# A hybrid decoder step on one core: in the output projection DVE makes the residual's low parts one tile behind the sums, and ACT scales the memory rows

## The chip, the core and the metric

The kernel runs on one NeuronCore of a Trainium2 chip. The metric is the device time of one execution in microseconds (us); lower is better. The engines are TensorE (PE), VectorE (DVE), ScalarE (ACT), GpSimd (POOL) and SyncE (SP). Each works through its own queue of instructions in program order; semaphores order them against each other. SP issues nearly all transfers from HBM.

## What is computed

One layer of a decoder, for 512 prompt tokens and 8 sample tokens (T = 520 columns in all), model width 1024. The part around the change, from the reference:

```python
def mixer_out(o_lat, pool_y, w_uv, w_out):
    o_mla = jnp.einsum('bthr,rhv->bthv', o_lat, w_uv).reshape(B, T, MLA_WIDTH)
    return jnp.concatenate([o_mla, pool_y], -1) @ w_out

def mem_kv(mem, mem_norm, w_mk, w_mv):
    B = mem.shape[0]
    m = rmsnorm(mem, mem_norm)
    return ((m @ w_mk).reshape(B, N_MEM, MEM_HEADS, MEM_HEAD_DIM),
            (m @ w_mv).reshape(B, N_MEM, MEM_HEADS, MEM_HEAD_DIM))
...
xp = xp + mixer_out(o_lat, py, w_uv[l], w_out[l])
mk, mv = mem_kv(mem_prompt, mem_norm[l], w_mk[l], w_mv[l])
xp = xp + mem_attend(rmsnorm(xp, norm_x[l]), mk, mv, w_xq[l], w_xo[l])
xp = xp + swiglu(rmsnorm(xp, norm_ffn[l]), w_gate[l], w_up[l], w_down[l])
```

Here `mem` has 256 tokens (`N_MEM`) of width 1024. Ahead of it stand the input projection, the causal attention of the prompt and the attention of the sample tokens into their paged cache.

## The kernel before

**Split products.** All large products run in a 4-byte format of TensorE that keeps fewer bits than float32. Each operand is therefore split into a high part (`*_hi`, rounded by an ACT copy) and a low part (`*_lo`, made on DVE as value minus high part), and each block product is three matmuls (`mm3`, L2051 to L2053): high times high, low times high, high times low. A weight tile (1024 x 128, 512 KB) is loaded into one of two raw buffers (`wraw`), ACT makes `whi` in two pieces of 128x512 (`split_w` of ACT, L964) and DVE makes `wlo` in two pieces (`split_w` of DVE, L1465). There are three such pairs of buffers; SP loads a weight tile once the low parts of the tile two before it are made.

**The output projection.** `for n, m in enumerate(OUT_ORDER)` with `OUT_ORDER = [6, 0, 1, 2, 3, 4, 5, 7]` walks over the eight 128-row tiles of the result; the text calls n the place. The columns go in two halves of 260 (`HALF`, f = 0 and 1). The first halves of tiles 0 to 5 were computed earlier, so places 1 to 6 compute only the second half (24 matmuls) and places 0 and 7 both (48). Place n reads weight slot `S_OUT + n`. The engines then do, for each place:

- PE: wait for the weights, then the matmuls. At place 6 (`MT_AT`) it then waits for the scaled memory rows and makes 16 transposes of them (L2458, four for each of `mt` 0 to 3).
- DVE: `split_w(S_OUT + n + 2)`, so the weights are split two places ahead; `add_residual` (L1495), the sum of the bank and `xT` for each half just computed; then the low parts `B_lo` (L1466) of both halves, which are an operand of the next projection. `low` waits for ACT's high part.
- ACT: `split_w(S_OUT + n + 2)`, then `B_hi` (L970) of both halves, each as soon as the sum is there.
- POOL: squares of the sums for the next norm (L860, L861).

**The memory rows.** `m_nat` holds the 256 memory tokens as two blocks of 128x1024 (float32). At place 4 ACT squares them with row sums into `mem_ss` (L1258); DVE makes mean plus epsilon (L1822), ACT the square root (L989). At place 5 DVE makes the reciprocal (L1825) and multiplies both blocks of `m_nat` by it (L1826, L1827), which is what PE's transposes wait for (`("memn",)`). At place 6 ACT and DVE turn the transposed rows into `mT_hi` and `mT_lo`, eight pieces of 128x256 each. They are read only by the memory projections, some 60 us later.

**What follows.** The query projection of the memory attention has slots `S_XQ` to `S_XQ + 7`. Its first tile (m = 0) may start only when `B_lo` of tile 7, the last place, is made, half by half: `split(("xo1", KD - 1, f))`. The order of work on each engine is the order in which the code stands; no planner moves anything.

Of the kernel before, what the change touches and what calls it, by code (L numbers as in the profile page):

```python
# [17 lines left out]
ALU = mybir.AluOpType  # L18
ACT = mybir.ActivationFunctionType
# [3 lines left out]
D = 1024  # L23
KD = D // P
# [4 lines left out]
HALF = [(0, TH), (TH, T)]  # L29
# [15 lines left out]
EPS = 1e-6  # L45
# [5 lines left out]
G_MIX, G_X, G_FFN, G_FIN, G_MEM, G_PS, G_Q, G_KV = 0, 8, 16, 24, 32, 40, 44, 47  # L51
# [16 lines left out]
NFIRST = 6  # L68
OUT_ORDER = [6, 0, 1, 2, 3, 4, 5, 7]
MT_AT = 6  # L70
# [206 lines left out]
ROOTS = ["n1", "nkv", "nq", "mem", "nx", "nf", "nz"]  # L277
# [21 lines left out]
def build(nc, a, consts, outs):  # L299
# [4 lines left out]
    with ctx:  # L304
# [17 lines left out]
        xT = keep("xT", [KD, T])  # L322
# [30 lines left out]
        mem_ss = keep("mem_ss", [4])  # L353
# [12 lines left out]
        B_hi = at("B_hi", [KD, T], F32R, b0)  # L366
        B_lo = at("B_lo", [KD, T], F32R, b0 + KD * RB)
# [96 lines left out]
        m_nat = at("m_nat", [2, D], F32, g0)  # L464
# [47 lines left out]
        def sem(name):  # L512
            return ctx.enter_context(nc.semaphore(name))
# [9 lines left out]
        root = sem("root")  # L523
# [31 lines left out]
        v_used = sem("v_used")  # L555
        vpad_set = sem("vpad_set")
        co_set = sem("co_set")
        mem_sq = sem("mem_sq")
        s_exp, c_exp = sem("s_exp"), sem("c_exp")
        sig_set = sem("sig_set")  # L560
        qcs_set = sem("qcs_set")
# [18 lines left out]
        def gain(row):  # L580
            return gT[:, row:row + 1]
# [372 lines left out]
        def _(act):  # L954
# [32 lines left out]
            def roots(norm, t):  # L987
                after(("ms", norm) if norm in ("nkv", "mem", "nq", "nx") else ("ms", norm, 1))
                act.activation(t, t, ACT.Sqrt).then_inc(root, 1)  # L989
# [263 lines left out]
            for n, m in enumerate(OUT_ORDER):  # L1253
                split_w(S_OUT + n + 2)
                if n == MT_AT - 2:
                    act.wait_ge(mem_in, 32)
                    for t in (0, 1):
                        act.activation(m_sq[:, t, :], m_nat[:, t, :], ACT.Square, accum_out=mem_ss[:, t:t + 1]).then_inc(mem_sq, 1)  # L1258
                for f, (c0, c1) in enumerate(HALF):
                    after(("xo1", m, f))  # L1260
                    high(("xo1", m, f), B_hi[:, m, c0:c1], xT[:, m, c0:c1], gain(G_X + m))
                if n == MT_AT - 2:
                    roots("mem", mem_ss[:, 2:4])
                if n == MT_AT:
                    for k in range(4):
                        b = full(act, ("mt", k))
                        act.activation(mT_hi[:, 2 * k, :], b[:, 0:NMEM], ACT.Copy, scale=gain(G_MEM + 2 * k))
                        high(("mt", k), mT_hi[:, 2 * k + 1, :], b[:, NMEM:2 * NMEM], gain(G_MEM + 2 * k + 1))
# [170 lines left out]
        def _(dve):  # L1439
            steps, splits, vals = [0], [0], [0]  # L1440

            def step(ins):

                steps[0] += 1
                ins.then_inc(dve_step, 1)
                dve.wait_ge(dve_step, steps[0])

            def value(key, ins):
                assert VAL[key] == vals[0], key
                vals[0] += 1  # L1450
                ins.then_inc(val, 1)
# [16 lines left out]
            def low(key, dst, src, high, g=None):  # L1468

                assert SPLIT[key] == splits[0], key  # L1470
                splits[0] += 1
                dve.wait_ge(hi, SPLIT[key] + 1)
                rest(dst, src, high, g).then_inc(lo, 1)

            def split_w(s):
                if s >= NSLOT:
                    return
                for i, (c0, c1) in enumerate(pieces(s)):
                    dve.wait_ge(w_hi, 2 * s + i + 1)
                    rest(wlo[:, s % SPL, c0:c1], wraw[:, s % RAW, c0:c1], whi[:, s % SPL, c0:c1]).then_inc(w_lo, 1)  # L1480
# [9 lines left out]
            def add_residual(key, out_key, m, f):  # L1490

                c0, c1 = HALF[f]
                b = full(dve, key)
                settle()
                ins = dve.tensor_tensor(xT[:, m, c0:c1], b[:, 0:TH], xT[:, m, c0:c1], ALU.add)  # L1495
                value(out_key, ins)
# [312 lines left out]
                return x.unsqueeze(2).to_broadcast([P, NB, n, NH])  # L1809


            split_w(S_OUT + 1)
            for n, m in enumerate(OUT_ORDER):
                split_w(S_OUT + n + 2)
                for f in (0, 1):
                    if f or m >= NFIRST:
                        add_residual(("o", m, f), ("xo1", m, f), m, f)
                for f, (c0, c1) in enumerate(HALF):
                    low(("xo1", m, f), B_lo[:, m, c0:c1], xT[:, m, c0:c1], B_hi[:, m, c0:c1], gain(G_X + m))
                if n == MT_AT - 2:  # L1820
                    dve.wait_ge(mem_sq, 2)
                    value(("ms", "mem"), dve.tensor_scalar(mem_ss[:, 2:4], mem_ss[:, 0:2], 1.0 / D, EPS, ALU.mult, ALU.add))  # L1822
                if n == MT_AT - 1:
                    dve.wait_ge(root, ROOTS.index("mem") + 1)
                    step(dve.reciprocal(mem_ss[:, 2:4], mem_ss[:, 2:4]))  # L1825
                    dve.tensor_scalar(m_nat[:, 0, :], m_nat[:, 0, :], mem_ss[:, 2:3], None, ALU.mult)  # L1826
                    value(("memn",), dve.tensor_scalar(m_nat[:, 1, :], m_nat[:, 1, :], mem_ss[:, 3:4], None, ALU.mult))  # L1827
                if n == MT_AT:
                    for k in range(4):
                        b = full(dve, ("mt", k))  # L1830
                        dve.wait_ge(hi, SPLIT["mt", k] + 1)
                        rest(mT_lo[:, 2 * k, :], b[:, 0:NMEM], mT_hi[:, 2 * k, :], gain(G_MEM + 2 * k))
                        low(("mt", k), mT_lo[:, 2 * k + 1, :], b[:, NMEM:2 * NMEM], mT_hi[:, 2 * k + 1, :],
                            gain(G_MEM + 2 * k + 1))


            def scores_of(g):
# [180 lines left out]
            for t in (0, 2, 4):  # L2018
                n = rows_of(t)
# [5 lines left out]
        def _(pe):  # L2025
# [14 lines left out]
            def after(key):  # L2040
                pe.wait_ge(val, VAL[key] + 1)
# [87 lines left out]
            for m in range(2, 10):  # L2129
# [3 lines left out]
                if m == 2:  # L2133
                    pe.wait_ge(cp_in, 16)
                    b = out(("cp",))
                    n = NB * NST
# [148 lines left out]
            n = NB * NH  # L2285
# [159 lines left out]
            for n, m in enumerate(OUT_ORDER):  # L2445
                weights(S_OUT + n)
                for f, (c0, c1) in enumerate(HALF):
                    if f or m >= NFIRST:
                        if f and n == 0:
                            split(("uvs",))  # L2450
                        tile(("o", m, f), S_OUT + n, A(c0, c1))
                if n == MT_AT:
                    after(("memn",))
                    for k in range(4):
                        b = out(("mt", k))
                        for c in (0, 1):
                            for t in (0, 1):
                                ins = pe.transpose(b[:, (2 * c + t) * P:(2 * c + t + 1) * P],  # L2458
                                                   m_nat[:, t, (2 * k + c) * P:(2 * k + c + 1) * P], ident[:, :])
                        filled(ins, ("mt", k))  # L2460
# [257 lines left out]
```

## Time and profile before

| | us |
|---|---|
| three runs | 882.51, 880.54, 878.08 |
| their median | 880.54 |
| the profiled execution, own time | 878.88 |
| its span in the profile | 877.1 |
| TensorE busy in the span | 800.4 |
| VectorE busy | 494.0 |
| ScalarE busy | 331.9 |
| granted TensorE clock, mean of the span | 0.972 |

The profile is of one execution; its times count from the start of the span. The output projection described above takes from about 231 to 273 us of it. The granted clock is given as a share of full speed: 1.00 is 2.4 GHz, 0.50 is 1.2 GHz, and a value between them is a stretch with some of both. An engine is shown idle with the instruction that ended its wait.

### The profile page before, as it was taken

The page shows a single profiled execution, that of the slowest core. Times are in us where ns is not written, and L with a number is a line of the kernel's source. Part 1 is how long each engine was busy: PE and PEld are TensorE (multiplying, and loading weights), DVE is VectorE, ACT ScalarE, POOL GpSimd, SP SyncE. Part 2 cuts the span into 40 slices and gives each one's busy share as a digit, 9 for nine tenths or more (in the row PEclk, how much of TensorE's full clock was granted, in tenths as well). Part 3 has the DMA queues.
Part 4 walks back from the last instruction along what each step waited for, and adds up shares of the span by engine and source line. Part 5 has one row for each costly group of instructions (what it writes and reads, how often), then busy time and mean ns, then how long its engine had stood idle before and what let it go on. Part 6 is the DMA issues. An engine that isn't in the chain of part 4 may idle for free.

```text
span 877.1 us, 16001 instructions
## 1 busy us (share of the span) xinstructions
PE 800.4 (91%) x6463; PEld 764.3 (87%) x6463; DVE 494.0 (56%) x1073; ACT 331.9 (38%) x730; POOL 115.7 (13%) x161
## 2 busy tenths in 40 slices
PE   5989998778979996699899899999999999999994
PEld 4979987655869996698799899999999999999994
DVE  5578465668575477665356565556665554322322
ACT  5313676612263323455333333333333332222312
POOL 0366103030172111000044000000000000000000
PEclk9999997999989999799999999999999999999997
DMA  7412336060575667954423143332333332332312
GB/s 217 131 50 79 91 99 264 1 263 26 169 264 187 217 176 232 319 168 129 138 80 90 56 116 94 97 92 82 92 97 97 96 98 85 115 90 85 90 43 98
DMA packets 141408, 109.94 MB, mean 125 GB/s; under 512 B 8983, under 2 KB 133872, under 8 KB 138255
## 3 DMA queue, kind: packets, MB, share of 16 engines
q1 hardware_dynamic: 134471, 90.32, 33.7%
q0 software_dynamic: 3104, 14.68, 5.2%
q10 hardware_dynamic: 3760, 3.92, 1.3%
q8 instruction: 51, 0.84, 0.4%
q14 instruction: 22, 0.18, 0.1%
HBM read 103.93 MB, written 5.20 MB: 124 GB/s over the span
## 4 chain that ended last, share of the span: by engine, by line
PE 62%; DMA 4%; DVE 2%; ACT 1%; issue 1%; ACTq 0%; SPq 0%; DVEq 0%
PE ps L2051 19%; PE ps L2052 19%; PE ps L2053 19%; DMA wraw<-in_w_mk_dram 2%; DMA wraw<-in_w_mv_dram 1%; PE ps L2555 1%; PE ps L2510 1%; PE ps L2512 1%; PE ps L2511 1%; DMA kv_slot<-in_cache_mem_v_dram 1%; PE ps L2630 0%; PE ps L2458 0%; DVE wlo L1465 0%; DVE rstd L1488 0%; DVE prod L1845 0%
## 5 line engine op out<-in xcount | busy, mean ns | idle before, releaser
L2051 PE MATMUL ps<-B_hi,whi 128*128 128x260 f32 x992 | 282.2, 284 | 9.3 <-DVE wlo L1465 3.7
L2052 PE MATMUL ps<-B_lo,whi 128*128 128x260 f32 x992 | 280.7, 283 | 0.0
L2053 PE MATMUL ps<-B_hi,wlo 128*128 128x260 f32 x992 | 280.2, 283 | 0.0
L1465 DVE TENSOR_TENSOR wlo<-wraw,whi 128x512 fp32r<-128x512 f32 (+1 forms) x262 | 178.6, 724 | 168.4 <-ACT whi L964 165.6
L964 ACT ACTIVATE whi<-wraw 128x512 fp32r<-128x512 f32 (+1 forms) x262 | 147.5, 613 | 209.5 <-PE ps L2053 157.7
L2051 PEld LDWEIGHTS ps<-B_hi,whi 128*128 128x128 f32 x992 | 187.5, 189 | 10.6 <-issue 7.9
L2052 PEld LDWEIGHTS ps<-B_lo,whi 128*128 128x128 f32 x992 | 187.7, 189 | 0.1
L2053 PEld LDWEIGHTS ps<-B_hi,wlo 128*128 128x128 f32 x992 | 187.6, 189 | 0.0
L2052 PE MATMUL ps<-h_lo,whi 128*128 128x260 f32 x352 | 99.7, 283 | 0.0
L2051 PE MATMUL ps<-h_hi,whi 128*128 128x260 f32 x352 | 99.4, 282 | 0.0
L2053 PE MATMUL ps<-h_hi,wlo 128*128 128x260 f32 x352 | 99.4, 282 | 0.0
L2051 PE MATMUL ps<-A_hi,whi 128*128 128x260 f32 x264 | 78.0, 296 | 4.6 <-DVE A_lo L1465 2.1
L2053 PE MATMUL ps<-A_hi,wlo 128*128 128x260 f32 x264 | 76.4, 289 | 0.5 <-issue 0.4
L2052 PE MATMUL ps<-A_lo,whi 128*128 128x260 f32 x264 | 76.2, 289 | 0.0
L2051 PEld LDWEIGHTS ps<-h_hi,whi 128*128 128x128 f32 x352 | 66.3, 188 | 0.0
L2053 PEld LDWEIGHTS ps<-h_hi,wlo 128*128 128x128 f32 x352 | 66.3, 188 | 0.0
L2052 PEld LDWEIGHTS ps<-h_lo,whi 128*128 128x128 f32 x352 | 66.2, 188 | 0.0
L2051 PEld LDWEIGHTS ps<-A_hi,whi 128*128 128x128 f32 x264 | 51.6, 196 | 7.8 <-issue 4.7
L2053 PEld LDWEIGHTS ps<-A_hi,wlo 128*128 128x128 f32 x264 | 51.5, 195 | 0.6 <-issue 0.6
L2052 PEld LDWEIGHTS ps<-A_lo,whi 128*128 128x128 f32 x264 | 51.6, 195 | 0.1
L1495 DVE TENSOR_TENSOR xT<-ps,xT 128x260 f32<-128x260 f32 x48 | 20.4, 426 | 45.4 <-PE ps L2053 39.2
L970 ACT ACTIVATE h_hi<-hv 128x260 fp32r<-128x260 f32 x44 | 18.6, 423 | 71.0 <-DVE hv L1983 71.0
(413 smaller groups left out, 1230.4 us busy)
## 6 DMA issues: line engine op xcount, KB each, us to landing
wraw<-in_w_gate_dram SPq DMA_DIRECT2D x22, 512.0 KB, 3.9
wraw<-in_w_up_dram SPq DMA_DIRECT2D x22, 512.0 KB, 3.8
kv_slot<-in_cache_mem_k_dram SPq DMA_DIRECT2D x8, 1024.0 KB, 8.6
kv_slot<-in_cache_mem_v_dram SPq DMA_DIRECT2D x8, 1024.0 KB, 6.9
wraw<-in_w_down_dram SPq DMA_DIRECT2D x16, 512.0 KB, 3.6
wraw<-in_w_out_dram SPq DMA_DIRECT2D x14, 512.0 KB, 4.0
wraw<-in_w_in_dram SPq DMA_DIRECT2D x9, 512.0 KB, 4.0
wraw<-in_w_xq_dram SPq DMA_DIRECT2D x8, 512.0 KB, 6.3
```

The costliest lines, as they stand in the source:

```text
L964: act.activation(whi[:, s % SPL, c0:c1], wraw[:, s % RAW, c0:c1], ACT.Copy).then_inc(w_hi, 1)
L970: act.activation(dst, src, ACT.Copy, scale=scale).then_inc(hi, 1)
L1465: return dve.tensor_tensor(dst, src, high.bitcast(F32), ALU.subtract)
L1495: ins = dve.tensor_tensor(xT[:, m, c0:c1], b[:, 0:TH], xT[:, m, c0:c1], ALU.add)
L2051: pe.matmul(dst, left[0], right[0], start=first, stop=False)
L2052: pe.matmul(dst, left[0], right[1], start=False, stop=False)
L2053: return pe.matmul(dst, left[1], right[0], start=False, stop=last)
L2510: pe.matmul(dst, left[0], right[0], start=first, stop=False, skip_group_check=True)
L2511: pe.matmul(dst, left[0], right[1], start=False, stop=False, skip_group_check=True)
L2512: ins = pe.matmul(dst, left[1], right[0], start=False, stop=last, skip_group_check=True)
L2555: ins = pe.matmul(accO[h * SQ:(h + 1) * SQ, 0:MD], Pv_pad[:, c:c + SQ], values_b[:, m2, h * MD:(h + 1) * MD], start=(b == 0 and m2 == 0), ...
```

## The change

Three things are changed, all between places 0 and 7 of the output projection.

- DVE makes `B_lo` of a place one place later, after the sum of the next place. The low parts of place 6 (tile 5) come still later, at place 7 behind the weight split, and those of place 7 after the loop.
- The multiplications of `m_nat` go from DVE to ACT, as two copies with a scale for each row, behind the high parts of place 5. DVE makes only the reciprocal. PE's transposes wait for a new semaphore.
- DVE's eight pieces of `mT_lo` move from place 6 (behind its sum and low parts, ahead of the split of `S_XQ + 1`) to place 7, behind the split of `S_XQ + 1` and the low parts of tile 5, and ahead of the two sums of place 7.

```diff
@@ ACT, loop over OUT_ORDER
                 if n == MT_AT - 2:
                     roots("mem", mem_ss[:, 2:4])
+                if n == MT_AT - 1:
+                    after(("memn",))
+                    for t in (0, 1):
+                        act.activation(m_nat[:, t, :], m_nat[:, t, :], ACT.Copy, scale=mem_ss[:, 2 + t:3 + t]).then_inc(mem_scaled, 1)
                 if n == MT_AT:
                     for k in range(4):
                         b = full(act, ("mt", k))
@@ DVE
+            def residual_low(m):
+                for f, (c0, c1) in enumerate(HALF):
+                    low(("xo1", m, f), B_lo[:, m, c0:c1], xT[:, m, c0:c1], B_hi[:, m, c0:c1], gain(G_X + m))
+
             split_w(S_OUT + 1)
             for n, m in enumerate(OUT_ORDER):
                 split_w(S_OUT + n + 2)
-                for f in (0, 1):
-                    if f or m >= NFIRST:
-                        add_residual(("o", m, f), ("xo1", m, f), m, f)
-                for f, (c0, c1) in enumerate(HALF):
-                    low(("xo1", m, f), B_lo[:, m, c0:c1], xT[:, m, c0:c1], B_hi[:, m, c0:c1], gain(G_X + m))
-                if n == MT_AT - 2:
-                    dve.wait_ge(mem_sq, 2)
-                    value(("ms", "mem"), dve.tensor_scalar(mem_ss[:, 2:4], mem_ss[:, 0:2], 1.0 / D, EPS, ALU.mult, ALU.add))
-                if n == MT_AT - 1:
-                    dve.wait_ge(root, ROOTS.index("mem") + 1)
-                    step(dve.reciprocal(mem_ss[:, 2:4], mem_ss[:, 2:4]))
-                    dve.tensor_scalar(m_nat[:, 0, :], m_nat[:, 0, :], mem_ss[:, 2:3], None, ALU.mult)
-                    value(("memn",), dve.tensor_scalar(m_nat[:, 1, :], m_nat[:, 1, :], mem_ss[:, 3:4], None, ALU.mult))
-                if n == MT_AT:
+                if n == MT_AT + 1:
+                    residual_low(OUT_ORDER[n - 1])
                     for k in range(4):
                         b = full(dve, ("mt", k))
                         dve.wait_ge(hi, SPLIT["mt", k] + 1)
                         rest(mT_lo[:, 2 * k, :], b[:, 0:NMEM], mT_hi[:, 2 * k, :], gain(G_MEM + 2 * k))
                         low(("mt", k), mT_lo[:, 2 * k + 1, :], b[:, NMEM:2 * NMEM], mT_hi[:, 2 * k + 1, :],
                             gain(G_MEM + 2 * k + 1))
+                for f in (0, 1):
+                    if f or m >= NFIRST:
+                        add_residual(("o", m, f), ("xo1", m, f), m, f)
+                if n == MT_AT - 1:
+                    dve.wait_ge(root, ROOTS.index("mem") + 1)
+                    value(("memn",), dve.reciprocal(mem_ss[:, 2:4], mem_ss[:, 2:4]))
+                if 0 < n <= MT_AT:
+                    residual_low(OUT_ORDER[n - 1])
+                if n == MT_AT - 2:
+                    dve.wait_ge(mem_sq, 2)
+                    value(("ms", "mem"), dve.tensor_scalar(mem_ss[:, 2:4], mem_ss[:, 0:2], 1.0 / D, EPS, ALU.mult, ALU.add))
+            residual_low(OUT_ORDER[KD - 1])
@@ PE, loop over OUT_ORDER
                 if n == MT_AT:
-                    after(("memn",))
+                    pe.wait_ge(mem_scaled, 2)
```

DVE's queue from the reciprocal of place 5 to the last low parts of place 7, as it was (`xT` rows are the sums, `wlo` rows the weight splits):

```order
L1825 RECIPROCAL mem_ss<-mem_ss 128x2
L1826 TENSOR_SCALAR m_nat<-m_nat,mem_ss 128x1024
L1827 TENSOR_SCALAR m_nat<-m_nat,mem_ss 128x1024
L1465 TENSOR_TENSOR wlo<-wraw,whi 128x512 x2
L1495 TENSOR_TENSOR xT<-ps,xT 128x260
L1466 SCALAR_TENSOR_TENSOR B_lo<-xT,gT,B_hi 128x260 x2
L1466 SCALAR_TENSOR_TENSOR mT_lo<-ps,gT,mT_hi 128x256 x8
L1465 TENSOR_TENSOR wlo<-wraw,whi 128x512 x2
L1495 TENSOR_TENSOR xT<-ps,xT 128x260 x2
L1466 SCALAR_TENSOR_TENSOR B_lo<-xT,gT,B_hi 128x260 x2
```

The same piece of DVE's queue now (the code's lines stand four to eight further down):

```order
L1836 RECIPROCAL mem_ss<-mem_ss 128x2
L1470 SCALAR_TENSOR_TENSOR B_lo<-xT,gT,B_hi 128x260 x2
L1469 TENSOR_TENSOR wlo<-wraw,whi 128x512 x2
L1499 TENSOR_TENSOR xT<-ps,xT 128x260
L1470 SCALAR_TENSOR_TENSOR B_lo<-xT,gT,B_hi 128x260 x2
L1469 TENSOR_TENSOR wlo<-wraw,whi 128x512 x2
L1470 SCALAR_TENSOR_TENSOR B_lo<-xT,gT,B_hi 128x260 x2
L1470 SCALAR_TENSOR_TENSOR mT_lo<-ps,gT,mT_hi 128x256 x8
L1499 TENSOR_TENSOR xT<-ps,xT 128x260 x2
L1470 SCALAR_TENSOR_TENSOR B_lo<-xT,gT,B_hi 128x260 x2
```

The two `m_nat` rows are gone, and the eight `mT_lo` rows with a pair of `B_lo` now stand between the last weight split and the two sums of place 7, where before nothing stood.

ACT's queue over places 5 and 6, as a difference (with `-` as it was, with `+` as it is):

```order
 L964 ACTIVATE whi<-wraw 128x512 x2
 L970 ACTIVATE B_hi<-xT,gT 128x260 x2
-L964 ACTIVATE whi<-wraw 128x512 x2
-L970 ACTIVATE B_hi<-xT,gT 128x260 x2
-L1267 ACTIVATE mT_hi<-ps,gT 128x256
+L1267 ACTIVATE m_nat<-m_nat,mem_ss 128x1024 x2
+L964 ACTIVATE whi<-wraw 128x512 x2
+L970 ACTIVATE B_hi<-xT,gT 128x260 x2
+L1271 ACTIVATE mT_hi<-ps,gT 128x256
```

Two instructions of 128x1024 stand on ACT ahead of the high parts of weight slot `S_XQ`, and so ahead of everything that follows there.

## Rows read from the trace of the kernel before

**Rows 1.** The page: span, TensorE's busy tenths in 40 slices, chain by engine.

```profile
span 877.1 us, 16001 instructions
...
PE   5989998778979996699899899999999999999994
...
PE 62%; DMA 4%; DVE 2%; ACT 1%; issue 1%; ACTq 0%; SPq 0%; DVEq 0%
```

**Rows 2.** Timeline of PE: start us, us, engine, line, what, count, [idle before, releaser].

```profile
253.27 0.39 PE L2051 MATMUL ps<-A_hi,whi 128*128 128x260 f32 x1 [1.78 <-DVE wlo L1465]
...
262.62 3.67 PE L2458 MATMUL ps<-ident,m_nat 128*128 128x128 f32 x16 [4.69 <-DVE m_nat L1827]
...
273.59 0.36 PE L2051 MATMUL ps<-B_hi,whi 128*128 128x260 f32 x1 [0.96 <-issue]
...
279.40 0.95 PE L2479 MATMUL ps<-ones,acc 128*128 128x1 f32 x8
```

**Rows 3.** Windows: stretch, length, busy PE PEld DVE ACT POOL, PEclk, DMA share, GB/s.

```profile
253.20:254.20 1.00, 0.93 (x6) 0.93 (x7) 0.36 (x2) 1.00 (x3) 0.50 (x1) 0.81 1.13 332
...
262.00:264.00 2.00, 1.38 (x7) 1.38 (x8) 2.00 (x3) 0.00 (x0) 1.09 (x2) 0.50 0.04 8
...
267.00:268.00 1.00, 1.00 (x8) 1.00 (x8) 1.00 (x4) 1.00 (x5) 0.00 (x0) 0.77 0.00 0
...
273.00:274.00 1.00, 0.41 (x3) 0.45 (x4) 0.82 (x3) 0.51 (x1) 0.73 (x1) 1.00 1.07 131
```

**Rows 4.** Timeline of DVE, place 1 and places 5 to 7.

```profile
240.69 0.42 DVE L1495 TENSOR_TENSOR xT<-ps,xT 128x260 f32<-128x260 f32 x1
...
257.61 1.29 DVE L1465 TENSOR_TENSOR wlo<-wraw,whi 128x512 fp32r<-128x512 f32 x2 [0.79 <-ACT whi L964]
258.82 0.42 DVE L1495 TENSOR_TENSOR xT<-ps,xT 128x260 f32<-128x260 f32 x1
...
260.51 1.03 DVE L1826 TENSOR_SCALAR m_nat<-m_nat,mem_ss 128x1024 f32<-128x1024 f32 x1
...
262.49 1.83 DVE L1465 TENSOR_TENSOR wlo<-wraw,whi 128x512 fp32r<-128x512 f32 x2
264.24 0.41 DVE L1495 TENSOR_TENSOR xT<-ps,xT 128x260 f32<-128x260 f32 x1
...
266.03 3.23 DVE L1466 SCALAR_TENSOR_TENSOR mT_lo<-ps,gT,mT_hi 128x256 fp32r<-128x256 f32 x8 [0.21 <-ACT mT_hi L970]
269.17 1.29 DVE L1465 TENSOR_TENSOR wlo<-wraw,whi 128x512 fp32r<-128x512 f32 x2
270.37 0.43 DVE L1495 TENSOR_TENSOR xT<-ps,xT 128x260 f32<-128x260 f32 x1
272.66 0.43 DVE L1495 TENSOR_TENSOR xT<-ps,xT 128x260 f32<-128x260 f32 x1 [1.86 <-PE ps L2053]
273.00 0.48 DVE L1466 SCALAR_TENSOR_TENSOR B_lo<-xT,gT,B_hi 128x260 fp32r<-128x260 f32 x1
```

**Rows 5.** Timeline of ACT, place 2 and places 4 to 7.

```profile
241.56 1.14 ACT L964 ACTIVATE whi<-wraw 128x512 fp32r<-128x512 f32 x2
...
251.16 1.15 ACT L964 ACTIVATE whi<-wraw 128x512 fp32r<-128x512 f32 x2 [1.98 <-DMA wraw<-in_w_out_dram]
...
256.85 0.20 ACT L989 ACTIVATE mem_ss<-mem_ss 128x2 f32<-128x2 f32 x1 [0.34 <-DVE mem_ss L1822]
256.95 1.14 ACT L964 ACTIVATE whi<-wraw 128x512 fp32r<-128x512 f32 x2
...
259.69 1.14 ACT L964 ACTIVATE whi<-wraw 128x512 fp32r<-128x512 f32 x2
...
264.69 0.51 ACT L970 ACTIVATE B_hi<-xT,gT 128x260 fp32r<-128x260 f32 x1 [3.46 <-DVE xT L1495]
...
267.96 1.20 ACT L964 ACTIVATE whi<-wraw 128x512 fp32r<-128x512 f32 x2
```

**Rows 6.** ACT in 234 to 276 us by line and shape: busy us, mean ns.

```profile
L1258 ACT ACTIVATE m_sq<-m_nat 128x1024 f32<-128x1024 f32 x2 | 2.1, 1048 | 0.0
```

More of the change, by code:

```diff
@@ L557, in build @@
         co_set = sem("co_set")
-        mem_sq = sem("mem_sq")
+        mem_sq, mem_scaled = sem("mem_sq"), sem("mem_scaled")
         s_exp, c_exp = sem("s_exp"), sem("c_exp")
```

## The prediction

> **What bounds the kernel now.** I read the page first. The chain that ended last is made of TensorE work for 62% of the span, and of hardly anything else [rows 1]. So a change matters only where it lengthens or shortens a time in which PE stands still, or PE's clock. Then I read PE's timeline over the output projection: the reader is to look at the brackets. PE stands three times. It waits 1.78 us ahead of place 6, for the low parts of weight slot S_OUT + 6. It waits 4.69 us ahead of the transposes, from 257.93 to 262.62, for DVE's scaled memory rows. And it waits 0.96 us, from 272.63 to 273.59, ahead of the first query tile [rows 2]. The last is called "issue", but the code has a wait there for B_lo of tile 7, and DVE starts that at 273.00 and needs 0.48 [rows 4]; 0.11 after its end PE starts.
>
> The windows give the clock. It was at its full 2.4 GHz until PE had stood for 1.78 us, fell to 1.2 GHz in 253.2 to 254.2 (mean 0.81), was low in 262 to 264 (0.50) and came back in 267 to 268 (0.77). After the 0.96 us stop it held: 1.00 in 273 to 274 [rows 3]. What a fall costs: the 24 matmuls of place 6 took from 253.27 to 257.93, 4.66 us, most of it at the low clock. The 48 of the first query tile took from 273.59 to 279.40 at full clock, so 24 take 2.90 [rows 2]. One fall costs 1.76 us.
>
> **The change, part by part.**
>
> *Places 0 to 4, low parts one place behind: 0.* DVE's sum of place 1 starts at 240.69; ACT's high part of it comes next, then ACT's split of the next weights at 241.56 [rows 4, 5], and DVE can start its own split only about 0.65 us later (257.61 against ACT's 256.95, [rows 4, 5]), at 242.2. That loop, sum, high part, whi, wlo, is left as it is; the B_lo pair lies in its shade in either order. It would be worth something only where ACT isn't the late one, and the place that did stop PE was late by a transfer: ACT waited 1.98 us for the weights of slot S_OUT + 6 [rows 5]. If the cover were gone, the price would be the stall of a B_lo pair behind ACT, a few tenths of a us for each place, and PE has its weights one place ahead anyway.
>
> *Place 4, the root: 0.34 earlier.* DVE's mean for the memory rows no longer stands behind B_lo of its own place, which waited for ACT. ACT waited 0.34 for it [rows 5]; that goes. All of ACT's and DVE's work of place 5 moves up by 0.34: whi at 256.6, wlo at 257.27, the sum at 258.48, the second high part done with its slot on ACT at 259.35 (where 259.69 stood, [rows 5]).
>
> *The scaling on ACT: transposes 1.0 earlier.* The trace has no ACT copy of 128x1024 with a scale per row. The nearest rows are the squares of the same shape, 1048 ns each [rows 6], and 1.03 us on DVE [rows 4]. A copy of 512 elements goes at a pitch of about 0.55 (two in 1.14, [rows 5]), so 1024 at twice that at most, 1.1. I take 1.15 each with 0.1 of overlap, so 2.2 for both, with 1.9 and 2.4 as bounds. They run from 259.35 to 261.55, and PE may start at 261.6 and not at 262.62. The two DVE instructions that are gone (2.05 us from 260.51) free DVE at a time when it then has to wait for ACT.
> The Trainium skill, page "ScalarE: Activation LUTs", section "Rules for kernel authors", says to use VectorE and not ScalarE for a multiplication, and the section "What ACT_TABLE_LOAD costs" gives 186 ns + 0.833 ns an element, and 93 ns more for a per-row operand: 1.13 us by an estimate from the page, so that ACT would be 0.1 us slower on each block than the DVE row. By that rule alone the move would lose 0.2 us.
> What decides here is the place in the queue: ACT can start 1.2 us earlier than DVE did (259.35 against 260.51).
>
> *What the copies push back on ACT.* The split of slot S_XQ stood at 259.69 and now starts at 261.45. Its DVE half starts 0.65 later, at 262.1, where it started at 262.49 [rows 4]. It took 1.83 there and 1.29 elsewhere. With 1.3 the sum of place 6 starts at 263.3, with 1.83 at 263.9; it was at 264.24. I take 263.3, since POOL's squares should be done by then, with 263.9 as the bound.
> POOL was busy for 1.09 us in the slow one's window and not at all in 267 to 268 [rows 3]. The Trainium skill, page "SBUF — State Buffer", section "SBUF: two separate sides", says that DVE with two SBUF inputs and GpSimd shut each other out for whole instructions; the pair of 1.83 beside the pair of 1.29 agrees with it.
>
> *Place 6 on ACT.* From B_hi at 264.69 to the split of S_XQ + 1 at 267.96 there were 3.27 us: the high part, eight mT_hi [rows 5]. The same chain now starts 0.94 earlier, so that split starts at 267.05, and DVE's at 267.7. Meanwhile DVE has finished B_lo of tile 4 by about 264.5 and stands for some 3 us: mT_lo, which filled this hole before (3.23 us from 266.03, [rows 4]), is now queued behind the split that it waits for.
>
> *Place 7 on DVE: this is the cost.* Behind the split (1.20 to the next start, 269.17 to 270.37) come B_lo of tile 5 (two at 0.4), mT_lo (8 in 3.14, from 266.03 to 269.17) and only then the sums [rows 4]:
> 267.7 + 1.2 + 0.8 + 3.14 = 272.85 for the sum of the first half, which could have gone at 270.37 before. Its end at 273.3 lets ACT make B_hi (0.51, [rows 5]), to 273.8; B_lo follows at 273.85, and PE starts 0.59 after that start, as it did (273.00 to 273.59): 274.45. Before: 273.59. So PE starts the query projection 0.85 later, or 1.45 later with the bound of 263.9. Behind this B_lo nothing else is queued that PE needs sooner. SP's next transfers wait for PE's end of place 7, not for DVE, so they go out no later than they did.
>
> *PE between them.* PE finishes place 7 earlier than at 272.63, by 1.0 if the clock returns as much earlier as the work does, by about 0.5 if it returns at the same time as before. It then stands from about 271.9 to 274.45, 2.3 to 2.9 us in place of 0.96. The nearest rows: after 1.78 the clock fell, after 0.96 it held. So I expect it to fall near the start of the query projection: 1.76 us more.
>
> **Sum:** 0.85 + 1.76 = 2.6 us longer. From 273.6 to 329 us PE is 9 tenths busy in each slice [rows 1], and the transfers behind it are issued when it ends, so a late start is carried through and not taken up. The profiled execution took 878.88, 1.66 under the median of the three runs; all four together have a mean of 880.0. I set the sum on that: 882.6.
>
> **The rivals.**
>
> 1. *The clock holds.* DVE is late as worked out, but the stop of 2.3 to 2.9 us doesn't bring the clock down, or the stop falls so that half of it counts. For it: only one stop of a like length is in the rows, and it stands just above 1.78. Against: it is longer than that one. Time: 0.85 to 1.45 more, 881.2.
> 2. *The other side: the earlier transposes carry through.* It decides at one point: DVE must have the mT_lo done by the end of place 7 on PE, so by about 271.9 and not 272.85, with B_hi not waited for. That needs ACT's queue to be 1 us quicker than I count, for instance copies at 0.9 each and a high part of place 6 that finds its sum ready. Then 1.0 is won, and with a clock that comes back as much earlier as one fall costs, 1.0 + 1.76 = 2.8: 877.2 to 879.0. A win over 0.5% isn't there even then.
> 3. *Nothing to see.* The two ends meet: DVE is late by only what the transposes won, and the clock holds: 880.0. Also the case that the order on DVE plays no part.
> 4. *The fall costs double.* After the stop of 4.69 us the clock was low in 262 to 264 and returned only in 267 to 268, so through more than the 3.67 us of transposes. If the first query tile is run low for that long, it is 2 x 1.76 + 1.45 = 5.0 more: 885.0.
>
> **How the numbers follow.** Chances: forecast 0.47, rival 1 0.20, rival 2 0.14, rival 3 0.11, rival 4 0.08. The four known executions lie between 878.1 and 882.5, so 2.2 to either side of any case. 0.5% is 4.4 us, about what a measurement can tell here. From the forecast and its neighbours the range goes down to rival 2's middle and up past rival 4's: 878.0 to 886.5. More than 0.5% faster needs rival 2 at its best and luck in the runs: 0.05. More than 0.5% slower is rival 4, and a part of the forecast: 0.12. The rest, 0.83, is within 0.5%.
>
> **What the profile after would show.** Right: the transposes start 0.7 to 1.2 us earlier against the wait ahead of place 6; mT_lo begins behind the split of S_XQ + 1; the first sum of place 7 starts with no idle time in front of it and later than PE's end of that half; PE stands 2 us or more ahead of the first query tile, and the windows after show a clock below 1.00. Wrong: DVE waits for PE ahead of the sums of place 7, as in [rows 4] (1.86). The copies at more than 1.3 us each would make the forecast too low, and a weight slot S_OUT + 6 that lands earlier would shift all of it, since it would take the 1.78 us stop away and hold the clock.

## The result, and the profile after

The changed kernel takes 884.55 us (median of 20 runs) against 881.22 for the kernel before (20 runs): the medians are 3.3 us apart. The ratio is 1.0048, with a 95% interval from 1.0026 to 1.0069: 0.48% or 4.2 us slower. One slow run of each kernel, of 2704 and of 921 us, is left out of the ratio. The kernels were run against each other once more later (e10 below): 1.0026, interval 1.0001 to 1.0051. The profiled execution has a span of 881.6 us, before 877.1 [rows 1].

PE's timeline after, the four places of [rows 2]; the columns are those of [rows 2]:

```profile
253.02 0.39 PE L2059 MATMUL ps<-A_hi,whi 128*128 128x260 f32 x1 [1.76 <-DVE wlo L1469]
...
261.04 3.34 PE L2466 MATMUL ps<-ident,m_nat 128*128 128x128 f32 x16 [3.35 <-ACT m_nat L1267]
...
274.16 0.56 PE L2059 MATMUL ps<-B_hi,whi 128*128 128x260 f32 x1 [4.02 <-issue]
...
281.50 0.95 PE L2487 MATMUL ps<-ones,acc 128*128 128x1 f32 x8
```

The first stop is as it was. The second is 1.3 us shorter: the transposes start 8.02 us behind place 6 and not 9.35. The third has grown from 0.96 to 4.02. And the first query tile took 7.34 us from its start to the narrow matmuls behind it, where it took 5.81. A measure that I use below for all kernels is **the stretch**, from PE's first matmul of place 6 to the narrow matmuls behind the first query tile: 26.13 before, 28.48 after, 2.35 longer.

The windows of PE's clock after (PEclk is the number behind the busy times of the five engines, the third from the end; compare [rows 3]):

```profile
253.20:254.20 1.00, 1.00 (x8) 1.00 (x9) 1.00 (x3) 1.00 (x4) 0.73 (x1) 0.73 1.16 386
...
262.00:264.00 2.00, 2.00 (x12) 2.00 (x10) 2.00 (x5) 1.22 (x5) 0.68 (x1) 0.52 0.04 8
264.00:266.00 2.00, 2.00 (x19) 2.00 (x18) 0.34 (x1) 2.00 (x7) 0.87 (x2) 1.00 0.00 0
...
270.00:272.00 2.00, 0.14 (x2) 0.00 (x0) 2.00 (x7) 0.00 (x0) 0.00 (x0) 1.00 0.41 61
...
273.00:274.00 1.00, 0.00 (x0) 0.00 (x0) 0.86 (x2) 0.97 (x2) 0.79 (x2) 1.00 0.98 393
274.00:275.00 1.00, 0.84 (x4) 0.87 (x5) 0.91 (x2) 0.06 (x1) 0.92 (x2) 0.57 0.95 333
275.00:276.00 1.00, 1.00 (x6) 1.00 (x6) 0.00 (x0) 0.00 (x0) 0.92 (x2) 0.50 1.30 387
276.00:278.00 2.00, 2.00 (x13) 2.00 (x12) 0.33 (x1) 0.99 (x2) 0.79 (x2) 0.61 1.02 398
```

The clock was back at about 263.9, some 3.5 us sooner than before (0.77 in 267 to 268, [rows 3], so about 267.5). With the earlier transposes, that let PE finish place 7 at 270.14; then it stood. The clock was still full in 273 to 274. It was low for nearly all of 274 to 275 (0.57), so it fell just as PE started again at 274.16, and it came back within 276 to 278 (0.61). For about 3.4 of its 7.34 us the first query tile ran at 1.2 GHz, through 14 of its 48 matmuls.

DVE after, places 5 to 7, against [rows 4]:

```profile
256.73 1.29 DVE L1469 TENSOR_TENSOR wlo<-wraw,whi 128x512 fp32r<-128x512 f32 x2 [1.64 <-ACT whi L964]
257.94 0.42 DVE L1499 TENSOR_TENSOR xT<-ps,xT 128x260 f32<-128x260 f32 x1
258.28 0.15 DVE L1836 RECIPROCAL mem_ss<-mem_ss 128x2 f32<-128x2 f32 x1
...
261.54 1.30 DVE L1469 TENSOR_TENSOR wlo<-wraw,whi 128x512 fp32r<-128x512 f32 x2 [1.96 <-ACT whi L964]
262.76 0.42 DVE L1499 TENSOR_TENSOR xT<-ps,xT 128x260 f32<-128x260 f32 x1
...
267.20 1.29 DVE L1469 TENSOR_TENSOR wlo<-wraw,whi 128x512 fp32r<-128x512 f32 x2 [2.86 <-ACT whi L964]
268.41 0.89 DVE L1470 SCALAR_TENSOR_TENSOR B_lo<-xT,gT,B_hi 128x260 fp32r<-128x260 f32 x2
269.21 3.22 DVE L1470 SCALAR_TENSOR_TENSOR mT_lo<-ps,gT,mT_hi 128x256 fp32r<-128x256 f32 x8
272.56 0.95 DVE L1499 TENSOR_TENSOR xT<-ps,xT 128x260 f32<-128x260 f32 x2
273.57 1.37 DVE L1470 SCALAR_TENSOR_TENSOR B_lo<-xT,gT,B_hi 128x260 fp32r<-128x260 f32 x2
```

DVE stands 2.86 us for the split of S_XQ + 1 (267.20) and then works with hardly a gap (0.13 us) through B_lo of tile 5, mT_lo and the two sums. The sums start at 272.56, 2.4 us after PE is done with place 7. Before, the second sum was the one that waited for PE (1.86, [rows 4]). Now PE waits for it.

ACT after, the same places, against [rows 5]:

```profile
255.97 0.20 ACT L989 ACTIVATE mem_ss<-mem_ss 128x2 f32<-128x2 f32 x1
256.08 1.14 ACT L964 ACTIVATE whi<-wraw 128x512 fp32r<-128x512 f32 x2
...
258.81 2.17 ACT L1267 ACTIVATE m_nat<-m_nat,mem_ss 128x1024 f32<-128x1024 f32 x2
260.89 1.13 ACT L964 ACTIVATE whi<-wraw 128x512 fp32r<-128x512 f32 x2
...
266.48 1.20 ACT L964 ACTIVATE whi<-wraw 128x512 fp32r<-128x512 f32 x2
273.02 1.03 ACT L970 ACTIVATE B_hi<-xT,gT 128x260 fp32r<-128x260 f32 x2 [5.34 <-DVE xT L1499]
```

The root has no wait in front of it any more. The two copies take 2.17 us together. PE starts the query tile 0.59 us after DVE starts B_lo of tile 7 (273.57 and 274.16), as it did before (273.00 and 273.59).

### The profile page after: what moved, and what is told of

It is laid out like the page before. It is cut to its first block, busy times and chain, and to the rows that moved or that the text cites. A ratio compares the mean times of both kernels' runs of the same rounds, so it can differ in the third digit from the quotient of the medians.

```text
span 881.6 us, 16001 instructions
## 1 busy us (share of the span) xinstructions
PE 803.9 (91%) x6463; PEld 768.1 (87%) x6463; DVE 492.3 (56%) x1071; ACT 333.7 (38%) x732; POOL 114.9 (13%) x161
## 4 chain that ended last, share of the span: by engine, by line
PE 64%; DMA 4%; DVE 4%; ACT 2%; issue 2%; ACTq 0%; SPq 0%; DVEq 0%
PE ps L2059 20%; PE ps L2061 20%; PE ps L2060 20%; DMA wraw<-in_w_mk_dram 2%; DVE wlo L1469 1%; DMA wraw<-in_w_mv_dram 1%; PE ps L2423 1%; PE ps L2563 1%; DMA wraw<-in_w_out_dram 1%; PE ps L2518 1%; PE ps L2520 1%; PE ps L2519 1%; DMA kv_slot<-in_cache_mem_v_dram 1%; ACT whi L964 1%; PE ps L2638 0%
## 5 line engine op out<-in xcount | busy, mean ns | idle before, releaser
L2061 PEld LDWEIGHTS ps<-B_hi,wlo 128*128 128x128 f32 x992 | 189.6, 191 | 0.0
```

Of the source, the lines that this page charges most:

```text
L2061: return pe.matmul(dst, left[1], right[0], start=False, stop=last)
```

## The experiments

All stretches in one table; "stop 2" is PE's wait ahead of the transposes, "stop 3" that ahead of the first query tile, "tile" from there to the narrow matmuls; the text also calls PE's wait ahead of place 6 "stop 1". Times in us. The ratio is that to the kernel before, with its 95% interval. It comes from 8 to 20 runs of the kernel named and 13 to 35 of the kernel before, run beside it. "Filled" means that PE worked there.

| kernel | stop 2 | stop 3 | tile | stretch | ratio |
|---|---|---|---|---|---|
| before | 4.69 | 0.96 | 5.81 | 26.13 | |
| changed | 3.35 | 4.02 | 7.34 | 28.48 | 1.0048 (1.0026 to 1.0069) |
| e1 changed, stop filled | 4.75 | filled | 5.82 | 26.83 | 1.0028 (0.9996 to 1.0060) |
| e2 before, mT_lo moved | 6.22 | 2.08 | 5.82 | 27.38 | 1.0014 (0.9989 to 1.0038) |
| e3 changed, mT_lo back | 4.74 | 1.07 | 5.81 | 24.12 | 0.9992 (0.9969 to 1.0015) |
| e4 before, scaling on ACT | 5.71 | 0.96 | 5.81 | 25.97 | 0.9977 (0.9952 to 1.0001) |
| e5 changed, scaling on DVE | 4.43 | 4.83 | 7.12 | 28.80 | 1.0026 (0.9999 to 1.0053) |
| e6 e3, low part early | 3.44 | 1.35 | 5.81 | 24.36 | 1.0004 (0.9977 to 1.0032) |
| e7 transposes last, ACT scales | 3.47 | 0 | 5.89 | 23.59 | 0.9995 (0.9970 to 1.0020) |
| e8 transposes last | 2.98 | 0 | 6.44 | 23.06 | 0.9949 (0.9923 to 0.9976) |
| e9 e8, rows early | 0 | 2.39 | 5.81 | 21.22 | 0.9955 (0.9927 to 0.9983) |
| e10 changed again | 4.84 | 3.94 | 7.33 | 28.41 | 1.0026 (1.0001 to 1.0051) |
| e11 before again | 5.67 | 0.96 | 5.81 | 26.02 | 1.0010 (0.9981 to 1.0039) |
| e12 e9, split behind sums | 0 | 0.85 | 5.82 | 19.57 | 0.9924 (0.9897 to 0.9950) |

The intervals of e1 to e7 all hold 1.0000, so of the single parts of the change only the stretch tells, from one profile each; e8, e9 and e12 are faster beyond their intervals.

**e1: the stop filled.**

```diff
@@ PE, end of place 7 of the changed kernel
+                if n == MT_AT + 1:
+                    weights(S_XQ)
+                    split(("xo1", 0, 1))
+                    for i in range(32):
+                        pe.matmul(accO[:, 0:TH], whi[:, S_XQ % SPL, 0:P], B_hi[:, 0, 0:TH], start=True, stop=True)
```

> The changed kernel, with 32 matmuls of 128x260 added on PE between the end of place 7 and the first query tile; they write a bank that nobody reads then, so they add no result. I measure the stretch from PE's first matmul of place 6 to the eight narrow matmuls behind the first query tile: 26.13 us before (253.27 to 279.40), 28.48 changed (253.02 to 281.50). Theory (DVE late, then the clock falls): the stop of 4.02 us ahead of the first query tile is filled, the clock stays at 1.00, the 48 matmuls of that tile take 5.8 us and not 7.3, and the stretch is 27.0; it does not go back to 26.1, since DVE is still late. Rival (the slow first query tile has another cause, a transfer or the low parts): it still takes 7.3 and the stretch stays at 28.5.

PE's timeline of e1, the added matmuls and the first of the query tile:

```profile
270.49 4.00 PE L2464 MATMUL ps<-B_hi,whi 128*128 128x260 f32 x32
274.46 0.36 PE L2059 MATMUL ps<-B_hi,whi 128*128 128x260 f32 x1
```

The query tile starts 21.01 us behind place 6, as in the changed kernel (21.14), and 0.59 us after DVE's B_lo of tile 7 (273.87), so it is DVE that it waits for and not the added matmuls. But the clock stays at 1.00, and the tile takes 5.82 and not 7.34. So 1.5 us of the 2.35 is the low clock that follows the stop, and that is shown, not only argued.

**e2: mT_lo alone moved, in the kernel before.**

```diff
@@ DVE
                 split_w(S_OUT + n + 2)
+                if n == MT_AT + 1:
+                    for k in range(4):
...
                 for f in (0, 1):
                     if f or m >= NFIRST:
                         add_residual(("o", m, f), ("xo1", m, f), m, f)
...
-                if n == MT_AT:
-                    for k in range(4):
...
```

> The kernel before, with one thing alone: DVE's eight mT_lo pieces go from place 6 to place 7, behind the split of S_XQ + 1 and ahead of the two sums. Theory (this move is the cost): the first query tile starts about 1.0 us later than before, after a stop of 2.0 us; if the clock falls the stretch is 28.6, if it holds 27.1 (before 26.13). Rival (the copies on ACT or the low parts one place behind are the cost): the stretch stays at 26.1.

```profile
274.47 0.36 PE L2051 MATMUL ps<-B_hi,whi 128*128 128x260 f32 x1 [2.08 <-issue]
```

The stop is 2.08 (expected 2.0), the stretch 27.38 (expected 27.1 with a clock that holds, and it held). The tile starts 21.56 us behind place 6, 1.24 later than before. The move by itself makes the stop.

**e3: mT_lo back, in the changed kernel, and with it the low parts of tile 5.**

```diff
@@ DVE
-                if n == MT_AT + 1:
-                    residual_low(OUT_ORDER[n - 1])
-                    for k in range(4):
...
                 if 0 < n <= MT_AT:
                     residual_low(OUT_ORDER[n - 1])
+                if n == MT_AT:
+                    residual_low(OUT_ORDER[n])
+                    for k in range(4):
...
```

> The changed kernel, with the mT_lo pieces and the low parts of tile 5 back at place 6, behind the sum; the copies on ACT and the low parts one place behind in places 1 to 5 stay. Theory: the transposes' early start is now carried through, the stop ahead of the first query tile is about 1 us again, no fall of the clock; the stretch is 23.9 us (PE's place 7 ended 17.1 after place 6 began in the changed kernel, plus 0.96, plus 5.8), total 4.6 us under the changed kernel. Rival (the low parts one place behind, or the copies, are the cost): 28 or more.

```profile
273.27 0.36 PE L2059 MATMUL ps<-B_hi,whi 128*128 128x260 f32 x1 [1.07 <-issue]
```

The stop is 1.07 again and the stretch 24.12 (expected 23.9), 4.36 under the changed kernel and 2.0 under the one before. With the low parts still one place behind in places 1 to 5 and the copies still on ACT, nothing of the loss is left in the stretch. The total, 0.9992, isn't told from the kernel before. In front of the sums of place 7 the changed kernel has 0.80 us of B_lo of tile 5 beside the 3.35 us of mT_lo; what that pair costs by itself was not run.

**e4 and e5: the copies on ACT alone, and the change without them.** e4 is the kernel before with the copies on ACT; e5 the changed kernel with the scaling back on DVE.

```diff
@@ e4, ACT of the kernel before (DVE keeps only the reciprocal, PE waits for mem_scaled)
+                if n == MT_AT - 1:
+                    after(("memn",))
+                    for t in (0, 1):
+                        act.activation(m_nat[:, t, :], m_nat[:, t, :], ACT.Copy, scale=mem_ss[:, 2 + t:3 + t]).then_inc(mem_scaled, 1)
@@ e5, DVE of the changed kernel (ACT's copies are gone, PE waits for memn)
-                    value(("memn",), dve.reciprocal(mem_ss[:, 2:4], mem_ss[:, 2:4]))
+                    step(dve.reciprocal(mem_ss[:, 2:4], mem_ss[:, 2:4]))
+                    dve.tensor_scalar(m_nat[:, 0, :], m_nat[:, 0, :], mem_ss[:, 2:3], None, ALU.mult)
+                    value(("memn",), dve.tensor_scalar(m_nat[:, 1, :], m_nat[:, 1, :], mem_ss[:, 3:4], None, ALU.mult))
```

> The kernel before, with only the scaling of the memory rows moved to ACT. Theory: transposes about 0.7 us earlier against place 6 (the 0.34 us of the root is not won here), the stretch 24.0 to 25.5 by when the clock returns, so 0.6 to 2 us shorter than before. Rival (ACT's queue can't bear two more copies): the split of S_XQ is late, the first query tile starts no earlier, the stretch is 26.1 or more.

> The changed kernel with the scaling back on DVE, at place 5 behind the reciprocal and ahead of the low parts of tile 3; low parts one place behind and mT_lo at place 7 as changed. The stretch, from PE's first matmul of place 6 to the narrow matmuls behind the first query tile, is 26.13 us before and 28.48 changed. Theory (DVE's queue at place 7 is the cost, the copies on ACT are not): the first query tile starts 20.5 to 21.5 us behind place 6 (before 20.3, changed 21.1) after a stop over 2 us, and the stretch is 27 to 28.5 by whether the clock falls. Rival (the two copies on ACT are the cost): the stretch is about 26.

PE's timeline of e5:

```profile
263.16 3.57 PE L2464 MATMUL ps<-ident,m_nat 128*128 128x128 f32 x16 [4.43 <-DVE m_nat L1834]
...
277.27 0.56 PE L2057 MATMUL ps<-B_hi,whi 128*128 128x260 f32 x1 [4.83 <-issue]
```

e4 fell short of what I expected: the transposes start 8.85 behind place 6 (0.5 sooner than in the first profile of before, no sooner than the 8.81 in its second, e11), the transposes and place 7 took 0.34 longer at the clock they were granted, and the stretch is 25.97, within 0.2 of before and outside the 24.0 to 25.5 expected. The copies on ACT cost nothing and by themselves win next to nothing. e5 (the rows above) is as bad as the whole change: the tile starts 21.68 behind place 6 after a stop of 4.83, and the stretch is 28.80; both lie 0.2 to 0.3 above what I expected. The copies on ACT aren't the cost.

e5 also shows where the earlier transposes come from. DVE does the scaling there, and the transposes start 7.57 us behind place 6 (e5's place 6 starts at 255.59), sooner than with the copies on ACT (8.02). With the low parts one place behind, DVE can scale right behind its sum; that alone brings the transposes forward (mT_lo, which e5 moves too, comes behind them).

**e6: the low part of tile 7's first half between the sums, on top of e3.**

```diff
@@ DVE, in the loop of the two sums
                         add_residual(("o", m, f), ("xo1", m, f), m, f)
+                        if n == KD - 1:
+                            c0, c1 = HALF[f]
+                            low(("xo1", m, f), B_lo[:, m, c0:c1], xT[:, m, c0:c1], B_hi[:, m, c0:c1], gain(G_X + m))
```

> The changed kernel with mT_lo and the low parts of tile 5 back at place 6, and the low part of tile 7's first half made between the two sums of place 7. Theory (the last stop is DVE's B_lo of the first half, queued behind the second sum): the stop of about 1 us ahead of the first query tile goes, and the stretch, 24.12 with mT_lo back alone, is 23.2. Rival (the stop is PE's own start-up between groups): it stays near 1 us and the stretch at 24.1.

DVE's timeline of e6 at place 7; PE finished the place at 271.16:

```profile
269.73 1.28 DVE L1469 TENSOR_TENSOR wlo<-wraw,whi 128x512 fp32r<-128x512 f32 x2
270.93 0.41 DVE L1499 TENSOR_TENSOR xT<-ps,xT 128x260 f32<-128x260 f32 x1
271.92 0.49 DVE L1470 SCALAR_TENSOR_TENSOR B_lo<-xT,gT,B_hi 128x260 fp32r<-128x260 f32 x1 [0.58 <-ACT B_hi L970]
272.55 0.43 DVE L1499 TENSOR_TENSOR xT<-ps,xT 128x260 f32<-128x260 f32 x1
```

My theory fell. The rival's numbers are nearer (1 us and 24.1 against 1.35 and 24.36), but not its reason: PE starts 0.59 us after that B_lo starts, as in the kernels above, so it waits for DVE. Even with mT_lo back, the first sum could start only at 270.93, behind the weight split; the low part then waits 0.58 for ACT's high part of it. That round trip (sum, B_hi, B_lo) is the stop now, 1.35 and not 0.

**e7, e8, e9: PE's transposes one place later.** e8 changes one number; e7 adds e4 and e6 to it; e9 moves only the transposes and mT and leaves squares, root and scaling where they were.

```diff
@@ e8 (and e7)
-MT_AT = 6
+MT_AT = 7
@@ e9: TR_AT = 7 where the order of banks, of low parts, ACT's mT_hi, DVE's mT_lo and PE's transposes ask for the place
-                if n == MT_AT:
+                if n == TR_AT:
                     after(("memn",))
```

> The kernel before, with the scaling on ACT, the low part of tile 7's first half between the sums of place 7, and the transposes of the memory rows, with all that prepares them, one place later: at the end of place 7. PE then has the 48 matmuls of place 7 to do while the rows are scaled, and the transposes to do while B_lo of tile 7 is made. Theory (what PE loses here is stops and the low clock that follows them): the stops of 4.7 and 1.0 us go, the stretch is 19.5 to 21.5 us (before 26.13), the total 5 to 6.5 us under before. Rival (the stretch is bound by ACT's and DVE's queues, not by the place of PE's wait): it is 24 or more.

> The kernel before, with one number changed: the transposes of the memory rows, with all that prepares them, one place later, at the end of place 7. DVE still scales. Theory: nearly all of the gain is in the place of PE's wait, so the stretch is 20 to 22.5 us; PE may stand up to 1.5 us ahead of the transposes or behind them. Rival (it needs the scaling on ACT too): 24 or more.

> The kernel before, with only PE's transposes, mT_hi and mT_lo moved to the end of place 7; squares, root and scaling (on DVE) stay at places 4 and 5. In the two kernels with everything moved, the squares at place 5 stood behind weights that landed late (ACT waited 1.8 to 2.0 us for them) and PE still stood 3.0 to 3.5 us for the scaled rows. Theory: here the rows are ready at 262.6, long before place 7 ends, so PE stands only about 1 us for the weights of place 7 and hardly ahead of the transposes; the first query tile starts 14 to 16 us behind place 6 (20.3 before), the stretch is 19.5 to 22 us (before 26.13, transposes last 23.1 and 23.6), total 4 to 6.5 us under before. Rival (the weights of place 7 or B_lo of tile 7 take the place of the wait): 23 or more.

Both e7 and e8 missed their ranges for the stretch, by 2.1 and 0.6 us, and e7's total (0.9995) is far from the 5 to 6.5 us expected. PE still stood 3.5 and 3.0 us for the scaled rows: ACT had waited 1.96 and 1.75 us for weights and began the squares only at 259.42 and 259.88, where it began them at 252.22 before. e9 takes that away. Its stretch of 21.22 is in its range, and its total, 0.45% or 4.0 us under before, is at the lower end of its own. PE's wait for the weights of place 7 was 2.11 us, not the 1 expected. The move of the scaling to ACT isn't needed. e9's DVE at place 7:

```profile
266.95 1.81 DVE L1466 TENSOR_TENSOR wlo<-wraw,whi 128x512 fp32r<-128x512 f32 x2
268.68 0.93 DVE L1496 TENSOR_TENSOR xT<-ps,xT 128x260 f32<-128x260 f32 x2
```

PE finished the transposes at 267.88 and stood 2.39 us: once more something, here the split of S_XQ + 1, stood in DVE's queue ahead of the two sums.

**e12: that split behind the sums, the fastest version.**

```diff
@@ ACT and DVE, on top of e9
-                split_w(S_OUT + n + 2)
+                if n < KD - 1:
+                    split_w(S_OUT + n + 2)
...
+                if n == KD - 1:
+                    split_w(S_OUT + n + 2)
                 if n == TR_AT:
```

> The kernel of the transposes last with the rows early, and one more edit: at place 7 ACT and DVE split S_XQ + 1 behind the high and low parts of tile 7 and not ahead of them. In that kernel PE stood 2.39 us ahead of the first query tile, since DVE's split (266.95 to 268.68) stood in front of the two sums. Theory (what DVE has queued ahead of the sums of place 7 is what PE stands for, here the split as in the changed kernel mT_lo): the stop goes to 0.5 us or less, since the transposes cover the low parts; the stretch is 18.8 to 19.8 us (21.22 without the edit), and the total falls by another 1.5 to 2.4 us. Rival (the split only moves: PE then stands for it ahead of the second query tile): a new stop of 1 us or more behind the narrow matmuls.

```profile
265.81 1.91 PE L2465 MATMUL ps<-ident,m_nat 128*128 128x128 f32 x16
268.57 0.36 PE L2058 MATMUL ps<-B_hi,whi 128*128 128x260 f32 x1 [0.85 <-issue]
274.39 0.95 PE L2486 MATMUL ps<-ones,acc 128*128 128x1 f32 x8
```

The stretch is 19.57, as expected; the stop is 0.85 and not under 0.5, and no new one appears behind the narrow matmuls. The time is 874.71 us against 881.07 for the kernel before, ratio 0.9924. It was not run beside the changed kernel, which is slower than the one before.

**e10 and e11: both kernels again.**

> The changed kernel as it is, for a second profile and more runs. Theory (DVE's queue at place 7, then a low clock): stop ahead of the first query tile over 3 us again, the stretch 28 to 29 us, the total 0.3 to 0.6% over before. If the first profile was a stray, the stretch lies within 1 us of 26.1. Rival for the total (the memory stage behind is lengthened too): from the narrow matmuls to the first matmul of the memory output projection it takes more than 152 us (before 150.8, changed 151.6).

> The kernel before as it is, for a second profile. Theory: the stretch is 25.5 to 26.7 us with the stops 4.7 and 1.0, and the memory stage's length moves by some us from one execution to the next (150.4 to 158.0 in nine profiles so far of kernels that don't touch it), which would make single totals useless for 2 us. If it is 150.8 again within 0.5, the longer stages of the other kernels are theirs.

PE's timeline of e10:

```profile
274.52 0.42 PE L2059 MATMUL ps<-B_hi,whi 128*128 128x260 f32 x1 [3.94 <-issue]
```

The changed kernel's total, 0.26% over, is just under the 0.3 to 0.6% that I expected. The stretch comes out at 28.41 and 26.02, within 0.11 us of the first profiles, though the kernel before stood 5.67 us at stop 2 this time: with a shorter stop 1 (0.70) its place 6 had run at full clock. The memory stage, from the narrow matmuls to the first matmul of the memory output projection, took 151.6 and 151.7 us in the changed kernel and 150.8 and 153.0 in the one before, and up to 158.0 in e1. It moves by more from one execution to the next than the change costs, so a single profile's span says nothing on 2 us. It was 155.4 us in e3, whose stretch is 2.0 us shorter than before and whose total isn't.

## Why the prediction was right, step by step

The forecast was 2.6 us longer, 882.6 within 878.0 to 886.5; measured are 884.55, and 3.3 to 4.2 us longer in the first comparison, 2.3 in the second. That range also holds the kernel before (881.22), so that the time lies in it says little. What bears the account is the stretch and its stops.

- *Places 0 to 4: 0.* Right: the stop ahead of place 6 is 1.76 against 1.78, and place 6 starts 0.25 us sooner, which is within what that start moves by.
- *The root 0.34 earlier.* Right: the 0.34 us of waiting is gone. In the profile the root comes 0.88 earlier (255.97 against 256.85), since ACT, which waits for a transfer in both, could also start on the weights of slot S_OUT + 6 0.54 earlier (250.62 against 251.16). With the old order it started as early in e2 (250.35), so that part need not be the change's.
- *The transposes 1.0 earlier.* They start at 261.04 and not 262.62; without those 0.54 us that is 1.04. Against place 6 it is 1.33, above the 0.7 to 1.2 that I gave as the sign. But I put it down to the scaling on ACT, since ACT could start 1.2 us before DVE did. That compares ACT with DVE in its old order. With the low parts one place behind DVE could have started as early (e5, 7.57 us behind place 6), and the copies alone bring little (e4, 8.85).
- *The copies.* 2.2 us for both was the estimate from the squares and the splits, 2.17 was measured. The Trainium skill's figures, page "ScalarE: Activation LUTs", section "What ACT_TABLE_LOAD costs", gave an estimate of 1.13 for one; the row of 2.17 for two that overlap agrees. The Trainium skill's advice, page "ScalarE: Activation LUTs", section "Rules for kernel authors", to use VectorE for a multiplication does not decide anything here: e4 is no slower than the kernel before.
- *The split of S_XQ.* I took 1.3 for DVE's part and kept 1.83 as the bound; it took 1.30. For the fast pair I looked at POOL in 267 to 268, though it ran from 269.17; POOL's rows show it idle from 266.41 to 270.94, so the reading holds. In the changed kernel POOL ended at 261.69, 0.15 us into the pair, and started again at 263.32, behind it.
- *Place 7 on DVE.* The sum of the first half was to start at 272.85; it did at 272.56, and place 6 had begun 0.25 sooner. PE's query tile was to start 0.85 later; against place 6 it is 0.82 (21.14 against 20.32). e2 and e3 show that mT_lo's place in the queue is the cause.
- *PE's stop.* Here a size was off. I had PE finish place 7 at 271.9 and stand 2.3 to 2.9 us. It finished at 270.14 and stood 4.02, because the transposes came earlier and the clock came back 3.5 us sooner. Against place 6, place 7 ended 2.24 us earlier, nearly the 2.8 that rival 2 hoped for on PE; DVE took all of it back, as the step before says.
- *The fall of the clock.* It fell, and cost 1.5 us (e1) where I had 1.76. My 1.76 took place 6 to the end of its last matmul (4.66 us) and the query tile only to the start of what follows (2.90 for 24). Measured alike, 24 matmuls at full clock take 3.14 (e4), and the fall costs 1.52. The reason I gave for the fall, that 2.3 us is longer than the 1.78 after which it had fallen, was too simple: the runs below show stops of up to 2.39 us after which it held. The stop that it did follow was 4.02 us, since I had PE's end wrong. So that the fall came true is in part luck.

The later start, 0.82, and the slower tile, 1.53, make the 2.35 of the stretch. The sum of 2.6 is near it, since DVE's part was right (0.85) and the fall was only 0.2 too dear. The first ratio of totals says 4.2 us, with an interval down to 2.3; the second says 2.3. What remains between 2.35 and 4.2 I cannot place: in the profiles it would lie behind the stretch, where the spread is larger than it. It may be no more than that spread.

## What to carry to other kernels

When work is moved to a later place in an engine's queue, look at what it is put in front of, not only at what it is taken away from: mT_lo was wanted 50 us later, filled a hole where it stood, and became what TensorE waits for where it was put, in front of the sums that feed the next product. A wait of TensorE won at one place is only worth something if the last link to the next product moves too; here it became a longer stop with a slower clock behind it. Before crediting a faster engine, work out when the old engine could start in the new order. The better cure was to put the wait elsewhere: PE's transposes behind the last tile, where they cover the low parts, and nothing in front of the last sums.

## What the runs showed of the hardware

- A stop of about 2 us does not settle the clock. It fell after stops of 1.76 to 1.78 us (before, changed, e6; 24 matmuls then took 4.7 us), and held after stops of the same 1.77 and 1.78 ahead of place 7 (e7, e8). It also held after 1.51 (e4, e5; 3.14 us), 1.59 (e2), 1.99 (e12), 2.08 (e2), 2.11 and 2.39 (both e9). After 3.94, 4.02 and 4.83 (changed twice, e5) it fell each time. Behind every wait of 2.98 to 6.22 us ahead of the transposes the sixteen took 3.1 to 3.7 us, and 1.91 with no wait (e9, e12).
- The clock's return did not move in step with the work. Counted from the start of place 6, the transposes came 1.3 us earlier and the clock some 3.3 us earlier, and place 7 ended 17.1 us behind that start and not 19.4, so it gained more than the wait that was cut.
- DVE's pair of 128x512 splits takes 1.29 to 2.26 us in the same kernel (e1), longer where POOL works beside it: 2.26 from 251.14, with POOL busy nearly throughout, and 1.29 from 267.50, with POOL idle. ACT's pair takes 1.13 to 1.20 in all the rows above.
